# Prompt attention with the transposes ahead of the next scores, and half of the normalisation on GpSimd

### What is the reference?

```python
def masked_softmax(s, mask):
    s = jnp.where(mask, s.astype(jnp.float32), NEG)
    return jnp.where(mask, jax.nn.softmax(s, axis=-1), 0.0)

def nsa_attend(q, q_pos, k_cmp, v_cmp, ks_blk, vs_blk, kw, vw, kw_pos, gates, table):
    ...
    s_c = jnp.einsum('btgrd,bngd->btgrn', q, k_cmp) * SCALE
    s_c = s_c + t5_bias(table, jnp.broadcast_to(dist_c[:, None, :], (tq, G_KV, nc)))[None]
    p_c = masked_softmax(s_c, (dist_c >= 0)[None, :, None, None, :])
    o_c = jnp.einsum('btgrn,bngd->btgrd', p_c, v_cmp)
    ...
    s_s = jnp.einsum('btgrd,btgkd->btgrk', q, k_sel) * SCALE + t5_bias(table, dist_s)
    p_s = masked_softmax(s_s, mask_s[..., None, :])
    o_s = jnp.einsum('btgrk,btgkd->btgrd', p_s, v_sel)
    ...
    s_w = jnp.einsum('btgrd,bkgd->btgrk', q, kw) * SCALE
    s_w = s_w + t5_bias(table, jnp.broadcast_to(dist_w[:, None, :], (tq, G_KV, kw.shape[1])))[None]
    p_w = masked_softmax(s_w, mask_w[None, :, None, None, :])
    o_w = jnp.einsum('btgrk,bkgd->btgrd', p_w, vw)
    return gates[..., 0:1] * o_c + gates[..., 1:2] * o_s + gates[..., 2:3] * o_w

def trunk_layer(x, l, v_first, past, p):
    h = x @ p['w_in'][l]
    ...
    o_a, wkv, v_first = rwkv_mixer(fa_mix, s0, v_first, l, p)
    ...
    merged = jax.nn.sigmoid(g_a) * (o_a @ p['w_up_a'][l]) + jax.nn.sigmoid(g_b) * (o_b @ p['w_up_b'][l])
    y = layer_norm(ALPHA * x + merged @ p['w_out'][l], p['ln_g'][l], p['ln_b'][l])
```

### What does the change do?

TensorE's unit is put in another order. It now waits for the normalised weights first, transposes head 0, then makes the scores of unit u+2 and a projection step, transposes head 1, makes the weighted sum of the unit before (u-1), and takes four projection steps. The transposed weights get two buffers, the second in the tail of `KNVC`. The normalisation of the first query half (128x512) is made by GpSimd, that of the second (128x1024) stays on VectorE; both wait for the same gate step. VectorE takes the output of unit u-2 instead of u-1 from PSUM. The table of filler steps is changed: five steps in a unit instead of seven for units 0 to 5, seven in units 6 and 7, four more behind `cb`, three more behind `vec` and two more behind `as2`. GpSimd's loads of odd keys stand among its multiplications.

```diff
@@ -103,16 +103,17 @@
     BEHIND.update({f"r{chunk}": 1, f"u{chunk}": 1, f"s{chunk}": chunk // (NCH - 1)})
 
 
-BEHIND_MIX = {"v0": 4, "v1": 4, "v2": 4, "v3": 4, "vec": 98, "mu": 5, "mu2": 3, "sq": 0, "var": 10, "gbc": 5, "bc2": 5,
+BEHIND_MIX = {"v0": 4, "v1": 4, "v2": 4, "v3": 4, "vec": 101, "mu": 5, "mu2": 3, "sq": 0, "var": 10, "gbc": 5, "bc2": 5,
               "h0": 12, "out0": 46, "h1": 12, "out1": 10}
-BEHIND_MIX.update({"cb": 8, "cbt": 3, "sc1": 4})
+BEHIND_MIX.update({"cb": 12, "cbt": 3, "sc1": 4})
 for unit in range(UNITS):
     if unit + 2 < UNITS:
         BEHIND_MIX[f"sc{unit + 2}"] = 1
-    BEHIND_MIX.update({f"pt0{unit}": 3, f"pt1{unit}": 3, f"o{unit}": 0})
-
+    BEHIND_MIX.update({f"pt0{unit}": 0, f"pt1{unit}": 4, f"o{unit}": 0})
+
+BEHIND_MIX[f"pt0{UNITS - 2}"] = BEHIND_MIX[f"pt0{UNITS - 1}"] = 3
 BEHIND_MIX[f"o{UNITS - 1}"] = 12
-BEHIND_MIX.update({"as0": 12, "as1": 36, "as2": 4, "as3": 3})
+BEHIND_MIX.update({"as0": 12, "as1": 36, "as2": 6, "as3": 3})
 
 
 def plan():
@@ -292,7 +293,8 @@
         HX, HY, HT = take(P, 2, 270), take(P, 2, 270), take(P, 2, 270)
         fresh()
         SS = [(take(P, 4, P), take(P, 4, 2 * P)) for _ in range(3)]
-        PTS, PCT, VCP = take(P, 2, 2, 3 * P), take(P, NG, SEQ), take(P, 4 * HD)
+        PTS = [take(P, 2, 2, 3 * P), KNVC[:, 8 * HD:8 * HD + 12 * P].rearrange("p (e b n) -> p e b n", e=2, b=2)]
+        PCT, VCP = take(P, NG, SEQ), take(P, 4 * HD)
         SCA = ARENA[:, used[0] - 2816:used[0] - 1792].rearrange("p (g t r n) -> p g t r n", t=2, r=4, n=32)
         NMC, RSC, CGC = (take(P, 2, NG, 4) for _ in range(3))
         NM, RSM, CG = ([take(P, 2, 4) for _ in range(3)] for _ in range(3))
@@ -379,8 +381,8 @@
         steps("cm", DEPTH * 2, a="ctx th", t="h out", v="x0 x x2 x3 x4 g out")
         steps("cb", DEPTH, t="sc pt", v="zero add max sub sum rc cg ok ps", a="exp pt")
         steps("sc", DEPTH * UNITS, t="s0 s1 s", v="add max", a="exp")
-        steps("pv", DEPTH * UNITS, t="pt0 pt1 o", v="rc cg ps", a="pt0 pt1")
-        steps("po", DEPTH * UNITS, v="o")
+        steps("pv", DEPTH * UNITS, t="pt0 pt1", v="rc cg ps", a="pt0 pt1", p="ps")
+        steps("po", DEPTH * UNITS, v="o", t="o")
         steps("as", DEPTH, t="sc0 sc1 pt n o tr", a="exp pt os", v="zero q gm gsr add max rc cg ps back")
         steps("zb", DEPTH, a="tanh", v="sz out")
         steps("mt", DEPTH, v="t1 t3 t2 t4")
@@ -712,9 +714,20 @@
                 for m in range(NB // 2):
                     load_keys(2 * m)
 
-                for m, u in ((3, UNITS - 3), (0, UNITS - 2), (1, UNITS - 1), (2, UNITS - 1)):
-                    po.wait_ge(*step("pv_t", L * UNITS + u, "pt1"))
-                    load_keys(2 * m + 1)
+                for u in range(UNITS):
+                    it = L * UNITS + u
+                    po.wait_ge(*step("pv_v", it, "cg"))
+                    x = SS[u % 3][0]
+                    weights = CG[u % 3][:, 0].unsqueeze(2).broadcast_to([P, 4, P])
+                    mark("pv_p", it, add(x[:, :, :], x[:, :, :], weights, ALU.mult), "ps")
+                    if u == UNITS - 2:
+                        po.wait_ge(*step("pv_t", it - 1, "pt1"))
+                        load_keys(7)
+                po.wait_ge(*step("pv_t", L * UNITS + UNITS - 2, "pt1"))
+                load_keys(1)
+                po.wait_ge(*step("pv_t", L * UNITS + UNITS - 1, "pt1"))
+                load_keys(3)
+                load_keys(5)
                 for odd in range(2):
                     po.wait_ge(*step("as_t", L, f"sc{odd}"))
                     for m in range(NB // 2):
@@ -1297,46 +1310,59 @@
                 pe.wait_ge(*step("sc_v", L * UNITS, "add"))
                 scores(1)
                 project(L, "sc1")
-                for u in range(UNITS):
+                def transposed(u, e):
+                    it = L * UNITS + u
+                    s0, s1 = SS[u % 3]
+                    for br in range(2):
+                        transpose(PB[:, 3 + br, 0:P], s0[:, 2 * e + br, :])
+                        for q in range(2):
+                            ins = transpose(PB[:, 3 + br, P + q * P:2 * P + q * P], s1[:, 2 * e + br, q * P:q * P + P])
+                    mark("pv_t", it, ins, f"pt{e}")
+
+                def weighted(u):
                     it = L * UNITS + u
                     g2, r = divmod(u, 4)
-                    if u + 2 < UNITS:
-                        pe.wait_ge(*step("sc_v", it + 1, "add"))
-                        scores(u + 2)
-                        project(L, f"sc{u + 2}")
-                    pe.wait_ge(*step("pv_v", it, "ps"))
-                    s0, s1 = SS[u % 3]
-                    for e in range(2):
-                        if e:
-                            pe.wait_ge(*step("pv_a", it, "pt0"))
-                        elif u:
-                            pe.wait_ge(*step("pv_a", it - 1, "pt1"))
-                        else:
-                            pe.wait_ge(*step("cb_a", L, "pt"))
-                        for br in range(2):
-                            transpose(PB[:, 3 + br, 0:P], s0[:, 2 * e + br, :])
-                            for q in range(2):
-                                ins = transpose(PB[:, 3 + br, P + q * P:2 * P + q * P], s1[:, 2 * e + br, q * P:q * P + P])
-                        mark("pv_t", it, ins, f"pt{e}")
-                        project(L, f"pt{e}{u}")
                     pe.wait_ge(*step("pv_a", it, "pt1"))
                     if u:
                         pe.wait_ge(*step("po_v", it - 1, "o"))
                     col = (u % 2) * 256
+                    pts = PTS[u % 2]
                     for br in range(2):
                         for t in range(2):
                             for e in range(2):
                                 v = VT[:, t, (2 * br + g2) * P + e * HD:(2 * br + g2) * P + e * HD + HD]
                                 if t == 0:
-                                    mm(PB[half(e), 5, col:col + 256], v, PTS[:, e, br, 0:SEQ], start=br == 0, stop=False)
+                                    mm(PB[half(e), 5, col:col + 256], v, pts[:, e, br, 0:SEQ], start=br == 0, stop=False)
                                 else:
-                                    mm(PB[half(e), 5, col + P:col + 256], v, PTS[:, e, br, SEQ:3 * P], start=False, stop=False)
+                                    mm(PB[half(e), 5, col + P:col + 256], v, pts[:, e, br, SEQ:3 * P], start=False, stop=False)
                     rows = slice(32 * r, 32 * r + NBLK)
                     for e in range(2):
                         g = 2 * g2 + e
                         ins = mm(PB[half(e), 5, col:col + 256], VCP[rows, g * HD:g * HD + HD], PCT[rows, g, :], start=False, stop=True)
-                    mark("pv_t", it, ins, "o")
-                    project(L, f"o{u}")
+                    mark("po_t", it, ins, "o")
+
+                for u in range(UNITS):
+                    it = L * UNITS + u
+                    pe.wait_ge(*step("pv_v", it, "ps"))
+                    pe.wait_ge(*step("pv_p", it, "ps"))
+                    if u:
+                        pe.wait_ge(*step("pv_a", it - 1, "pt1"))
+                    else:
+                        pe.wait_ge(*step("cb_a", L, "pt"))
+                    transposed(u, 0)
+                    if u + 2 < UNITS:
+                        pe.wait_ge(*step("sc_v", it + 1, "add"))
+                        scores(u + 2)
+                        project(L, f"sc{u + 2}")
+                    else:
+                        project(L, f"pt0{u}")
+                    pe.wait_ge(*step("pv_a", it, "pt0"))
+                    transposed(u, 1)
+                    if u:
+                        weighted(u - 1)
+                    project(L, f"pt1{u}")
+                weighted(UNITS - 1)
+                project(L, f"o{UNITS - 1}")
 
                 before(pe, "po_v", (L + 1) * UNITS)
                 before(pe, "sc_v", (L + 1) * UNITS)
@@ -1656,13 +1682,13 @@
                     it = L * UNITS + u
                     if u + 1 < UNITS:
                         exponentials(u + 1)
-                    if u + 2 < UNITS:
-                        take_out(L, f"sc{u + 2}")
                     for e in range(2):
+                        if e and u + 2 < UNITS:
+                            take_out(L, f"sc{u + 2}")
                         sc.wait_ge(*step("pv_t", it, f"pt{e}"))
-                        if e == 0 and u:
-                            sc.wait_ge(*step("pv_t", it - 1, "o"))
-                        mark("pv_a", it, copy(PTS[:, e], PB[:, 3:5, 0:3 * P]), f"pt{e}")
+                        if e == 0 and u > 1:
+                            sc.wait_ge(*step("po_t", it - 2, "o"))
+                        mark("pv_a", it, copy(PTS[u % 2][:, e], PB[:, 3:5, 0:3 * P]), f"pt{e}")
                         take_out(L, f"pt{e}{u}")
                     take_out(L, f"o{u}")
 
@@ -2165,7 +2191,7 @@
 
                 def taken(u):
                     it = L * UNITS + u
```

(12 more changed lines are left out.)

### Where does the old version spend its time?

How to read it: one execution, slowest core, us unless ns; L and a number is a source line. 1 busy time by engine, 2 the same in 40 slices (tenths; PEclk the granted TensorE clock), 3 DMA queues, 4 the chain that set the end, 5 groups by cost and what they waited for, 6 DMA issues and landing times.

```text
span 2163.5 us, 48812 instructions
## 1 busy us (share of the span) xinstructions
PE 2119.7 (98%) x21488; PEld 1870.2 (86%) x21488; DVE 1061.7 (49%) x1780; ACT 412.1 (19%) x1181; POOL 505.4 (23%) x377
## 2 busy tenths in 40 slices
PE   8999999999999999999999999999999999999997
PEld 8999977777777779999999999777777877799996
DVE  3564344443726523773655543444437165237745
ACT  1111112222103411110111121222221043111002
POOL 3343300002011114334323343000020112134331
PEclk9999999999999999999999999999999999999999
DMA  7544332335542365444344443332264434544541
GB/s 277 184 167 157 127 138 101 101 100 210 205 137 98 114 224 189 158 169 173 127 166 170 161 157 127 119 101 101 101 217 169 137 118 144 207 171 162 174 173 65
DMA packets 88979, 329.50 MB, mean 152 GB/s; under 512 B 11904, under 2 KB 11920, under 8 KB 86464
## 3 DMA queue, kind: packets, MB, share of 16 engines
q1 hardware_dynamic: 74592, 268.60, 35.7%
q0 software_dynamic: 11872, 53.59, 7.0%
q10 hardware_dynamic: 2304, 4.20, 0.6%
HBM read 315.91 MB, written 18.82 MB: 155 GB/s over the span
## 4 chain that ended last, share of the span: by engine, by line
PE 88%; DVE 7%; DMA 3%; issue 1%; ACT 0%; POOL 0%; SPq 0%; DVEq 0%; POOLq 0%
PE PB L783 24%; PE PB L833 3%; PE PB L851 3%; PE PB L847 3%; PE PB L837 3%; PE PB L842 3%; PE PB L824 3%; PE PB L827 3%; PE PB L1239 3%; DMA WT<-in_w_all 2%; PE PB L808 1%; PE PB L907 1%; PE PB L989 1%; PE PB L972 1%; PE PB L974 1%; PE PB L967 1%
## 5 line engine op out<-in xcount | busy, mean ns | idle before, releaser
L783 PE MATMUL PB<-XT,WT 128*128 128x264 f32 (+1 forms) x2816 | 692.7, 395 | 1.6 <-DMA WT<-in_w_all 1.5
L783 PEld LDWEIGHTS PB<-XT,WT 128*128 128x128 f32 (+1 forms) x2816 | 508.8, 189 | 103.4 <-issue 15.2
L1438 ACT ACTIVATE VT<-PB 128x132 f32<-128x132 f32 (+2 forms) x280 | 79.1, 291 | 581.3 <-PE PB L837 132.6
L1438 ACT ACTIVATE ARENA<-PB 128x128 f32<-128x128 f32 (+6 forms) x185 | 75.5, 430 | 233.7 <-PE PB L1089 62.2
L618 POOL DMA_DIRECT2D out<-in_c_win x16 | 8.1, 506 | 457.2 <-DVE ARENA L2005 457.2
L618 POOL DMA_DIRECT2D ARENA<-in_c_sel x64 | 40.0, 625 | 230.3 <-issue 230.3
L639 POOL TENSOR_TENSOR TOEP<-WT 128x1024 f32<-128x1024 f32 x20 | 47.2, 2358 | 186.0 <-PE PB L837 133.8
L639 POOL TENSOR_TENSOR TOEP<-H 128x1024 f32<-128x1024 f32 x20 | 48.2, 2408 | 138.3 <-PE PB L837 133.9
L833 PE MATMUL PB<-ARENA,TOEP 128*128 128x132 f32 x640 | 78.6, 276 | 1.7 <-POOL TOEP L642 1.7
L837 PE MATMUL PB<-ARENA,TOEP 128*128 128x132 f32 x640 | 78.5, 276 | 0.0
L842 PE MATMUL PB<-ARENA,TOEP 128*128 128x132 f32 x640 | 78.5, 276 | 0.0
(11 more groups left out here) (456 smaller groups left out, 4134.3 us busy)
## 6 DMA issues: line engine op xcount, KB each, us to landing
WT<-in_w_all SPq DMA_DIRECT2D x340, 512.0 KB, 4.5
H<-in_w_all SPq DMA_DIRECT2D x120, 512.0 KB, 4.6
KNVC<-in_w_all SPq DMA_DIRECT2D x40, 512.0 KB, 4.2
out<-in_c_win POOLq DMA_DIRECT2D x16, 512.0 KB, 5.1
ARENA<-in_c_cmp POOLq DMA_DIRECT2D x64, 128.0 KB, 5.2
ARENA<-in_c_sel POOLq DMA_DIRECT2D x64, 128.0 KB, 4.0
TOEP<-in_toep POOLq DMA_DIRECT2D x2, 2048.0 KB, 9.2
ARENA<-in_states POOLq DMA_DIRECT2D x4, 1024.0 KB, 11.2
```

The source lines that it names most:

```text
L783: ins = mm(PB[rows, bank, 0:T], WT[:, s, k, 0:rows.stop - rows.start], x, start=start, stop=stop)
L1438: return act(out, in_, ACT.Copy)
```

### How fast was the old version?

| what | value |
|---|---|
| time, median of 3 | 2168.15 us (2166.66 to 2174.38) |
| profiled execution: its own time, span | 2165.16 us, 2163.5 us |
| busy: PE, PEld | 2119.7 us (98%), 1870.2 us (86%) |
| busy: DVE, ACT, POOL | 1061.7 us (49%), 412.1 us (19%), 505.4 us (23%) |
| granted TensorE clock | 0.996 |
| the chain that ended last | PE 88%, DVE 7%, DMA 3% |
| projection steps (L783), busy PE, records | 692.7 us, x2816, two records for one step |
| PE waits, 660 to 800 us (one layer) | 1.8 us for DVE L2186, 0.8 us for ACT L1438 before L1368, 0.3 us for a DMA |

### What did the forecast say?

TensorE was taken to bound the stretch, the new order closing a loop longer than its work. Terms 1.4 + 2.7 + 3.25 - 0.8 - 0.8 = 5.75 us a layer, 11.5 in both, gave 2179 us, range 2167 to 2189.

### Faster or slower?

The edit cost 1.3% of the run time.

The changed kernel takes 2194.74 us, median of 4 (2190.96 to 2199.41), against 2167.4 us for the kernel before: a ratio of 1.0127, with a 95% interval of 1.0104 to 1.0150. That is slower by 1.3%, about 27 us, and outside the predicted range of 2167 to 2189 us.

A forecast was written before the change was run, and what follows sets the result against it.

The forecast's parts named there:

- The loop is longer than TensorE's work, so TensorE waits.: Steady units of the prompt attention: loop about 7.8 us against 7.15 us of TensorE work, 0.65 us idle in each of five.
- The parts of the loop up to the normalisation: Steady unit: scores to VectorE's start 1.71 us, then bias, maxima, reciprocal and gate 4.01 us.
- Normalisation about 1.25 us, because GpSimd's 512 elements end with VectorE's 1024.: Loop's normalisation: about 1.25 us instead of 1.83, as GpSimd, at 2358 ns for 1024 elements, should end about with VectorE.
- 1.4 us more ahead of unit 0: four added steps delay the second scores by 2 us, the shorter normalisation returns 0.6.: TensorE's 1.81 us wait ahead of unit 0 grows by 1.4 us: 2 us later second scores, 0.6 returned.
- About 2.7 us behind unit 0.: Unit 0, which has no weighted sum (2.03 us) to fill the loop: TensorE idle about 2.7 us.
- A unit needs 7.15 us, and one break less saves 0.1 us.: TensorE's work with five steps, not seven, at about 0.49 us each; one group break fewer in each of eight units.
- the wait of the decode attention: Decode attention: a 0.8 us wait that two more filler steps fill, counted as a gain in each layer.

### Why the direction was right and the size wrong

**The main cause.** The scores of unit u+2 were put behind TensorE's wait for unit u's normalised weights. That closes a loop: scores, bias and maxima and gate on VectorE, normalisation, transposes, and only then the next scores. In the changed kernel it takes 8.72 us in a steady unit, where TensorE has 7.64 us of work. Thirteen waits for the weights add up to 23.5 us, against 3.6 us in two before. With the scores put back ahead of the wait (three of a unit's five filler steps then stand between its transposes), and GpSimd's half, the second buffer and the later weighted sum kept, the kernel took 2165.3 us against 2165.2 for the kernel before: ratio 0.9995 (0.9977 to 1.0013), where the change as made has 1.0127 (1.0104 to 1.0150).

**"The loop is longer than TensorE's work, so TensorE waits."** Right. The parts of the loop up to the normalisation were right too: 1.71 us forecast and 1.70 measured from scores to VectorE's start, 4.01 and 4.06 to the start of the multiplication, 0.80 and 0.78 for the transposes.

**"Normalisation about 1.25 us, because GpSimd's 512 elements end with VectorE's 1024."** Wrong, and the term that made the loop too short: 7.8 us forecast, 8.72 measured. It was taken from a GpSimd operation of 2358 ns for 1024 elements, halved. GpSimd took 2.08 us for 512, 0.83 us more than forecast, and 0.10 us went by until TensorE started. In twelve loops 0.92 us are 11 us. GpSimd ended 0.89 us after VectorE's operation ended, whether it had started 0.05 or 0.32 us behind it, and multiplying or adding, by the spread weights or by the tile itself, it took 2.08 us: for the most part it ran behind VectorE's operation and not beside it. The Trainium skill says in "SBUF — State Buffer", section "SBUF: two separate sides", that VectorE and GpSimd share a pair of SBUF ports as an exclusive lock, and that an operation of VectorE with two SBUF inputs, if it starts first, has the pair to its end. The trace agrees, with the 0.89 us at both starts. So the split doesn't shorten the normalisation, it lengthens it, from VectorE's 1.83 us to 2.12 from VectorE's start. That VectorE's operation is what held it up is argued from these ends; no unit was run with VectorE idle. With the whole normalisation back on VectorE the loop was 8.41 us, still above the work, and the kernel still slow (ratio 1.0081, 1.0054 to 1.0108). And in the old order GpSimd's half cost nothing (ratio 1.0005, 0.9987 to 1.0023), since the weights were not awaited there.

**"1.4 us more ahead of unit 0: four added steps delay the second scores by 2 us, the shorter normalisation returns 0.6."** Wrong in mechanism and size: the wait went from 1.81 to 4.33 us, 2.5 us more in each layer. Where the second scores stand doesn't matter to it, since the weights follow them at a fixed distance: from the second scores (those of unit 1) to the transposes it is 7.53 us before and 7.87 after, in both layers, though in the second layer the second scores came 10.86 us behind the first ones instead of 7.61. The wait grew by these 0.34 us, GpSimd's later end, and by 2.2 us of work (the scores of unit 2 and a step) that filled it before and now stand behind it. The forecast left that work out.

**"About 2.7 us behind unit 0."** Near as a wait, 2.79 and 2.38 us in the two layers, but by luck: it was worked out for a loop of 7.8 us at full clock, and this loop took 10.69 us, at a low clock that lengthened TensorE's own pieces too. With the first wait filled and the clock full, this wait was 3.23 us.

**The clock.** It was missing from the sum, which took every piece at its length at full clock. Behind the 4.33 us wait the granted clock read 0.50 (1.2 GHz), and transposes and scores took 4.30 us instead of 2.27. The loops concerned took 10.69 and 9.55 us in the first layer and 10.69 in the second instead of 8.72, 4.8 us in all. The kernel before has some of this too: behind its wait of 1.82 us in the second layer the granted clock read 0.79 (1760 to 1765 us), and the pieces up to the next transposes took about 1.5 us longer than in the first. Filling only the first wait let the next one grow to 3.23 us and the clock fell there (0.79 in the next 5 us, a loop of 10.36). Filling both waits, with sixteen steps per layer taken from the end of the section, kept the clock full and brought the kernel to 2172.1 us, ratio 1.0030 (1.0015 to 1.0045). So about three quarters of the net loss hung on the start of each layer, idle time and clock together. The steady loops cost 15.5 us (ten of 1.55, that is 8.72 and 0.98 for the two steps put elsewhere, against 8.15 before), of which about 6.5 are left net of the smaller waits that went elsewhere and of first waits that are shorter there than before the change. The Trainium skill's page "TensorE: Matmul & The Clock Gate", section "What's actually happening", says that activity is what releases the throttle; here the clock fell behind the long waits of the attention, and stayed full in it once they were filled, which agrees.

**"A unit needs 7.15 us, and one break less saves 0.1 us."** Wrong on the work: two steps less saved 0.51 us and not 0.98. Transposes followed by scores or by the weighted sum take 0.78 and 0.75 us, where transposes followed by projection steps took 0.65 (0.71 right behind a wait), and the five steps took 2.60 us where the seven took 3.31. This doesn't lengthen a loop that is bound elsewhere, but it means that even without any wait the new order gains nothing from its fewer pieces.

**The sum again, by the traces.** From the second scores to the start of the last weighted sum's last part the first layer took 66.36 us before and 78.61 after, the second 67.86 and 77.77, with ten projection steps less in each. At 0.49 us a step that is 12.25 + 9.91 + 9.8 = 32.0 us lost in the attention. The forecast had 13.1 us there (all its terms but the wait of the decode attention). Of the other 18.9 the longer loops are 11.0, the clock 3.3 (4.8 less the 1.5 of the kernel before), the first waits 2.2, and the breaks that saved nothing 1.6: 18.1 together. Against the 32.0, about 6 us of smaller waits went elsewhere, net; 3.7 us of them in the RWKV mixer and in the decode attention, where three and two more steps stand, and the forecast had counted 1.6. The difference is 26 us, beside 25.5 by the spans.

### What carries over to other kernels?

Where an engine feeds a chain that comes back to it, add up the whole way round, and keep the piece that feeds the chain ahead of the wait that ends it; a thinner filler doesn't help while that loop is the longer. Price a split between VectorE and GpSimd, where VectorE's operation has two inputs in SBUF, near one operation after the other, unless a trace shows them side by side: here 1.23 us and 1.18 (half of 2358 ns) are 2.41, the measured end was 2.12 us behind VectorE's start, and VectorE alone did both in 1.83. Halving the larger GpSimd operation and taking it as simultaneous gave a figure that was 0.83 us short. When a change lets TensorE wait for some microseconds, read the clock of the stretch behind the wait as well, and after filling one wait look at the next.

### What did the runs show of the hardware?

- GpSimd's operation over 128x512 f32 beside VectorE's over 128x1024 took 2.06 to 2.08 us in all units of the changed kernel, and as much in four forms; in a steady unit it ended 0.89 us after VectorE's. It took 1.80 us when it started 0.27 us later, and ended 0.89 us after VectorE's again.
- VectorE's operation was not slowed by it: 1.22 to 1.23 us.
- The clock doesn't follow from the length of one wait alone: a first wait of 2.16 us had slow transposes behind it in one kernel (1.52 us for six, GpSimd's half alone in the old order) and fast ones in another (0.85 us, the scores put back), both in the first layer.
- The clock fell without a wait as well. In the kernel before, 64 matmuls of 64x15 (3.75 us, from 665.65 us) stand ahead of the first scores of the first layer; behind them the granted clock read 0.67 with TensorE busy all of the 5 us. Behind the same matmuls it read 1.00 in the second layer, and in the changed kernel 1.00 in the first layer and 0.66 in the second:

```profile
670.00:675.00 5.00, 5.00 (x17) 3.51 (x16) 4.14 (x15) 0.59 (x2) 3.54 (x5) 0.67 0.61 201
```

- Transposes cost TensorE 0.65 us for six when projection steps follow (0.71 right behind a wait), and 0.75 to 0.78 us when smaller matmuls follow.
